# The opening of a two-layer hybrid attention block: modulation by pairs of tiles, and five panels of the first mixer abreast

**Trace summary.** One profiled execution on the slowest core, in us unless ns is written; L12 is line 12 of the kernel. 1 busy time (PEld: TensorE's weight loads), 2 busy tenths in 40 slices (PEclk: granted clock), 3 DMA queues, 4 the chain that ended last, 5 costly groups with the idle time before them and its releaser, 6 DMA issues.

```text
span 2493.0 us, 48205 instructions
## 1 busy us (share of the span) xinstructions
PE 2425.6 (97%) x21704; PEld 1475.6 (59%) x21704; DVE 818.2 (33%) x1729; ACT 600.4 (24%) x1245; POOL 82.8 (3%) x87
## 2 busy tenths in 40 slices
PE   6999999999999999999999999999999999999998
PEld 3554564455555554444444444655757667888887
DVE  2452334253554542121110001433354657421101
ACT  3253323132223311020000001343233333211100
POOL 0000000000100100000000000000000110000000
PEclk9999999999999999999999999999999999999999
DMA  7101111223231434223222223303122112245443
GB/s 288 59 18 68 52 51 51 94 86 132 83 137 65 147 108 161 76 100 103 76 77 79 79 78 121 112 29 108 60 77 71 62 61 70 71 143 169 153 153 108
DMA packets 64396, 238.92 MB, mean 96 GB/s; under 512 B 7008, under 2 KB 8048, under 8 KB 63424
## 3 DMA queue, kind: packets, MB, share of 16 engines
q1 hardware_dynamic: 61824, 220.23, 26.1%
q0 software_dynamic: 2368, 15.61, 1.7%
HBM read 234.76 MB, written 1.05 MB: 95 GB/s over the span
## 4 chain that ended last, share of the span: by engine, by line
PE 94%; DVE 2%; ACT 1%; issue 1%; DMA 1%; SPq 0%; DVEq 0%; ACTq 0%
PE psum L420 92%; PE psum L702 2%; DMA arena<-panels 1%; SPq L2223 0%; DVE arena L1151 0%; ACT arena L744 0%; DVE arena L1422 0%; DVE arena L1424 0%; DVE arena L1407 0%; DVE arena L1718 0%; ACT normed L652 0%; ACT arena L754 0%; DVE arena L1685 0%; DVE arena L1671 0%; DVE softmax_stats L719 0%
## 5 line engine op out<-in xcount | busy, mean ns | idle before, releaser
L420 PE MATMUL psum<-normed,panel_ring 128*128 128x512 f32 (+1 forms) x3136 | 1135.1, 512 | 9.2 <-ACT normed L652 6.1
L420 PEld LDWEIGHTS psum<-normed,panel_ring 128*128 128x128 f32 x3136 | 579.1, 190 | 448.4 <-issue 395.7
L420 PE MATMUL psum<-arena,panel_ring 128*128 128x512 f32 (+1 forms) x1792 | 597.6, 489 | 0.0
L420 PE MATMUL psum<-arena 64*64 64x64 f32 (+6 forms) x13528 | 493.7, 247 | 19.5 <-issue 9.0
L420 PEld LDWEIGHTS psum<-arena 64*64 64x64 f32 (+3 forms) x13528 | 334.5, 137 | 233.0 <-issue 179.1
L420 PEld LDWEIGHTS psum<-arena,panel_ring 128*128 128x128 f32 x1792 | 335.9, 190 | 229.1 <-issue 205.3
L719 DVE TENSOR_REDUCE softmax_stats<-psum 128x1 f32<-128x512 f32 (+1 forms) x144 | 83.7, 600 | 172.6 <-PE psum L420 171.4
L744 ACT ACTIVATE arena<-psum,softmax_stats 128x512 f32<-128x512 f32 (+1 forms) x144 | 87.9, 614 | 211.0 <-PE psum L702 102.3
L1916 DVE TENSOR_TENSOR arena<-arena 128x512 f32<-128x512 f32 (+1 forms) x64 | 35.8, 559 | 298.1 <-ACT arena L1903 298.1
L1792 DVE SCALAR_TENSOR_TENSOR arena<-psum,modulation,arena 128x256 f32<-128x256 f32 x24 | 10.9, 481 | 304.8 <-PE psum L420 304.8
L1903 ACT ACTIVATE arena<-psum 128x512 f32<-128x512 f32 (+1 forms) x64 | 31.5, 492 | 292.7 <-PE psum L420 292.7
(11 more groups left out here) (166 smaller groups left out, 1278.9 us busy)
## 6 DMA issues: line engine op xcount, KB each, us to landing
panel_ring<-panels SPq DMA_DIRECT2D x398, 512.0 KB, 3.5
arena<-panels SPq DMA_DIRECT2D x16, 512.0 KB, 14.7
arena<-small_b POOLq DMA_DIRECT2D x2, 2176.0 KB, 9.7
arena<-bias_d POOLq DMA_DIRECT2D x2, 2048.0 KB, 9.6
arena<-x_t SPq DMA_DIRECT2D x2, 1024.0 KB, 7.3
arena<-x_t POOLq DMA_DIRECT2D x1, 2048.0 KB, 14.3
arena<-const_r POOLq DMA_DIRECT2D x2, 800.0 KB, 6.3
arena<-small_c POOLq DMA_DIRECT2D x2, 768.0 KB, 4.5
```

The costliest lines, as they stand in the source:

```text
L420: return nc.tensor.matmul(out, lhsT, rhs, start=start, stop=stop, skip_group_check=check)
```

**Old kernel.**

| | before |
|---|---|
| median of 3 runs | 2490.64 us (2489.87 to 2491.21) |
| profiled execution, its own time | 2494.77 us |
| its span | 2493.0 us |
| TensorE (PE) busy | 2425.6 us, 97% |
| VectorE (DVE) busy | 818.2 us, 33% |
| ScalarE (ACT) busy | 600.4 us, 24% |
| share of the chain that ended last | PE 94%, DVE 2%, ACT 1%, DMA 1% |
| TensorE waiting for modulation panels, first 125 us | 19.7 us in 3 waits, the longest 15.4 us |

**Reference program.**

```python
mod_lat = (jax.nn.silu(c) @ w_ada[l] + b_ada[l])[:, None, :]
mod_ctx = (jax.nn.silu(c_ctx) @ w_ada[l] + b_ada[l])[None, None, :]
sh1, sc1, gt1, sh2, sc2, gt2 = jnp.split(mod_lat, 6, axis=-1)
# rms_norm(x, g) = x * rsqrt(mean(x * x) + eps) * g;  modulate(h, shift, scale) = h * (1 + scale) + shift
p_l = modulate(rms_norm(x, lp['g_norm1']), sh1, sc1) @ lp['w_in']
p_c = modulate(rms_norm(xc, lp['g_norm1']), csh1, csc1) @ lp['w_in']
a_l, b_l, c_l, d_l, g_l = _split(p_l, (A_IN, B_IN, C_IN, D_IN, GATE_IN))
# mixer A: q (8 heads), k, v (2 heads each) of width 64; q and k get an RMS norm per head, and rope on the latent half
q = rms_norm(q.reshape(b, t, A_HEADS, HEAD_DIM), q_gain)
k = rms_norm(k.reshape(b, t, A_KV_HEADS, HEAD_DIM), k_gain)
```

**Patch.** The 16 early modulation panels are loaded in another order: each group of four now holds the shift and the scale of the same two norm tiles. The transposed rows of a group give two tiles' shift and scale at once, and a count (`opening_modulation`) releases these two tiles. The normalisation is cut after two tiles (`ahead=2`), and the token sums are placed ahead of the first group. ScalarE modulates two tiles per step. Mixer A's five panels in layer 0 are held open in five PSUM banks, and each takes the two tiles that are ready; the next modulation group is placed between. The q and k panels' loads are put between the groups: three after group 0, two after group 1. A's sums of squares, roots, reciprocals and rotations follow in the last round and beside the values' and B's panels. The vectors derived for later stages move from the start to a stage of their own. Layer 1 keeps its order.

```diff
     def stage_ada(l, groups, ..., opening):
-                if l == 0 and g < 4:
+                if opening:
                     four = [early[:, 4 * g + j, :, :] for j in range(4)]
                     e.wait_ge(early_in[g].h, 64)
...
+                    two = slice(2 * g, 2 * g + 2)
+                    bada = vec[:, l, VEC["b_ada"]:VEC["b_ada"] + 16].rearrange("p (a k) -> p a k", a=2)[:, :, two]
+                    cols = ps[:, :P].rearrange("p (a k x) -> p a k x", a=2, k=2)
+                    for a in range(2):
+                        p = nc.vector.tensor_tensor(mod[:, l, 8 * a + 2 * g:8 * a + 2 * g + 2, :], cols[:, a, :, 0:2],
+                                                    bada[:, a, :].unsqueeze(2).broadcast_to([P, 2, 2]), ALU.add)
+                    p.then_inc(turned.freed(turned_of(n)), 1)
+                    turned.wait_freed(e, turned_of(n))
+                    gain = vec[:, l, VEC["g1"] + 2 * g:VEC["g1"] + 2 * g + 2].unsqueeze(2).broadcast_to([P, 2, 2])
+                    p = nc.vector.scalar_tensor_tensor(sc_h[:, l, 0, two, :], mod[:, l, 8 + 2 * g:10 + 2 * g, :], 1.0, gain,
+                                                       ALU.add, ALU.mult)
+                    p.then_inc(opening.h, 1)
+                    if g == 3:
+                        e.wait_ge(opening.h, opening.at(4))
+                        nc.vector.tensor_copy(norm_cols[:, 0:1], eps).then_inc(mod_ready.h, 1)
+                        e.wait_ge(mod_ready.h, mod_ready.at(1))
+                    yield
+                    continue
...
     def stage_squares(name, acc, bank, base, zeroed):
-            e.wait_ge(small_in.h, small_in.at(32))
-            nc.scalar.activation(norm_cols[:, 0:1], eps, ACT.Sqrt)
+            e.wait_ge(zeroed.h, zeroed.at(1))
+            nc.scalar.activation(norm_cols[:, 0:1], csil_wide[:, 0, 31:32], ACT.Sqrt)
...
     def stage_scale(..., ahead=KT):
                     nc.vector.tensor_tensor(h[:, k, tok], x[:, k, tok], psum[:, bank, :n], ALU.mult).then_inc(scaled.h, 1)
+                if k + 1 == ahead < KT:
+                    yield
...
     def stage_modulate(..., opening=None):
-            e.wait_ge(mod_ready.h, mod_ready.at(4 * l + (3 if which else 1)))
+            if not opening:
+                e.wait_ge(mod_ready.h, mod_ready.at(4 * l + (3 if which else 1)))
             for k in range(KT):
+                if opening and k % 2 == 0:
+                    e.wait_ge(opening.h, opening.at(k // 2 + 1))
                 e.wait_ge(scaled.h, scaled.at(k + 1))
...
+                if opening and k % 2 == 1:
+                    yield
...
     def stage_a(l, at, ready, loadable, turned, scaled=None):
+                                (("proj", [0, 1, 2, 5, 4] if scaled else [0, 1, 2], 5), ("sums", [3], 5), ("rots", [4], 5),
+                             ("values", [1] if scaled else [5], 1)))
...
+        def sum_squares(e, s):
+            e.wait_ge(squared.h, squared.at(s + 1))
+            ps = sums.take(e)
+            mm(ps[:, :n_of[s]], blk, sq[:, s % 2, :n_of[s]], True, True).then_inc(sums.full.h, 1)
+
+        def rotate(e, s):
+            e.wait_ge(normed.h, normed.at(s + 1))
+            ps = rots.take(e)
+            mm(ps[:, :SEQ], consts[:, T_PA:T_PA + P], tile[s][:, -SEQ:], True, True).then_inc(rots.full.h, 1)
+
+        def pe_abreast(e):
+            parts = []
+            for two in range(KT // 2):
+                for s in range(5):
+                    if two == 0:
+                        ps = proj.take(e)
+                        w, slot_in, n_in = stream.take(l, P_A + (s + 4) % 5)
+                        e.wait_ge(slot_in.h, n_in)
+                        if s == 4:
+                            e.wait_ge(scaled.h, scaled.at(KT))
+                        parts.append((ps, w))
+                    ps, w = parts[s]
+                    for k in (2 * two, 2 * two + 1):
+                        if s == 0:
+                            e.wait_ge(ready.h, ready.at(k + 1))
+                        p = mm(ps, w[:, k, :], h[:, k, :], k == 0, k == KT - 1)
+                        if k == KT - 2:
+                            p.then_inc(panels_begun.h, 1)
+                        if k == KT - 1:
+                            p.then_inc(proj.full.h, 1)
+                    if two == KT // 2 - 1 and 1 <= s <= 3:
+                        sum_squares(e, s - 1)
+                    yield
+            e.wait_ge(proj.free.h, proj.free.at(2))
+            for i, _ in enumerate(panel_tm(e, vb, l, P_A + 5)):
+                if i == 4:
+                    sum_squares(e, 3)
+                    e.wait_ge(consts_t_in.h, consts_t_in.at(16 * (l + 1)))
+                    e.wait_ge(proj.free.h, proj.free.at(5))
+                if i in (4, 7):
+                    rotate(e, i // 7)
+                yield
+            sum_squares(e, 4)
+            for s in (2, 3, 4):
+                rotate(e, s)
+                yield
+
+        def evacuate(e, s):
+            if s >= 2:
+                e.wait_ge(sums.full.h, sums.full.at(s - 1))
+            ps = proj.arrived(e)
+            nc.scalar.activation(sq[:, s % 2, :n_of[s]], ps[:, :n_of[s]], ACT.Square).then_inc(squared.h, 1)
+            nc.scalar.activation(tile[s], ps[:, :n_of[s]], ACT.Copy).then_inc(proj.free.h, 1)
+
+        def root(e, s):
+            ps = sums.arrived(e)
+            if s >= 2:
+                e.wait_ge(normed.h, normed.at(s - 1))
+            nc.scalar.activation(tmp[:, s % 2, :n_of[s]], ps[:, :n_of[s]], ACT.Sqrt, bias=eps, scale=1.0 / HD).then_inc(sums.free.h, 1)
+
+        def act_abreast(e):
...
+            yield from idle(15)
+            for s in range(5):
+                evacuate(e, s)
+                if s in (1, 2):
+                    root(e, s - 1)
+                yield
+            yield from idle(2)
+            root(e, 2)
+            yield from idle(3)
+            root(e, 3)
+            yield from idle(2)
+            ps = vb.arrived(e)
+            nc.scalar.activation(v.rearrange("p a b -> p (a b)"), ps, ACT.Copy).then_inc(vb.free.h, 1)
+            yield
+            root(e, 4)
+            yield
+            yield
+            yield
...
+        def dve_abreast(e):
+            yield from idle(16)
+            normalise(e, 0)
+            yield
+            normalise(e, 1)
+            yield from idle(7)
+            turn(e, 0)
+            normalise(e, 2)
+            yield from idle(3)
+            turn(e, 1)
+            normalise(e, 3)
+            yield
+            turn(e, 2)
+            normalise(e, 4)
+            yield
+            turn(e, 3)
+            yield
+            turn(e, 4)
...
-    place(stage_start())
-    squares = stage_squares("x", rstd0, 0, start_sums)
-    first = stage_ada(0, range(0, 4), ROW3, TURN3)
-    place(squares, 1)
-    place(first, 5)
+    stage, padded = stage_start()
+    place(stage)
+    opening = sem("opening_modulation")
+    squares = stage_squares("x", rstd0, 4, start_sums, padded)
+    first = stage_ada(0, range(0, 4), ROW3, TURN3, opening)
     place(squares)
-    stage, scaled = stage_scale("norm1_0", 0, full_row, 0, start_sums)
+    stage, first_scaled = stage_scale("norm1_0", 0, full_row, 4, start_sums, ahead=2)
     place(stage, 1)
-    place(first, 5)
+    place(first, 3)
+    place(stage, 1)
+    place(first, 2)
+    first_norm, ready = stage_modulate("norm1_0", 0, 0, full_row, first_scaled, opening)
+    place(first_norm, 1)
     place(stage)
-    place(first)
-    stage, ready = stage_modulate("norm1_0", 0, 0, full_row, scaled)
-    place(stage)
+    place(stage_derive())
...
-        place(stage, 8)
-        for late in behind:
-            place(late)
-        place(stage, 40)
-        for _ in range(2):
-            place(b_stage, 8)
-            place(stage, 1)
-        place(b_stage, 9)
+        if l == 0:
+            for _ in range(3):
+                place(stage, 3)
+                place(first, 4)
+                place(stage, 1)
+                place(first, 1)
+                place(first_norm, 1)
+                place(stage, 1)
+            place(stage, 13)
+            for _ in range(3):
+                place(b_stage, 8)
+                place(stage, 1)
+            place(b_stage, 1)
+        else:
+            place(stage, 8)
+            for late in behind:
+                place(late)
+            place(stage, 40)
+            for _ in range(2):
+                place(b_stage, 8)
+                place(stage, 1)
+            place(b_stage, 9)
...
-                eng.dma_start(early[:, n, :, :], panels[0, P_ADA + n].rearrange("p (k m) -> p k m", k=KT)).then_inc(early_in[n // 4].h, 16)
+                which = 8 * (n % 4 // 2) + 2 * (n // 4) + n % 2
+                eng.dma_start(early[:, n, :, :], panels[0, P_ADA + which].rearrange("p (k m) -> p k m", k=KT)).then_inc(early_in[n // 4].h, 16)
+                for slot in {3: (0, 1, 2), 7: (3, 4)}.get(n, ()):
+                    l, i = stream.order[slot]
```

(86 more changed lines are left out.)

**Forecast.** Loads were taken to bound the kernel until 37.5 us, then TensorE. Equal work at 24 + 6.8 + about 1 = 31.8 us, against 37.5 + 2.8 = 40.3, saves 8.5 us: 2482.2 us predicted, range 2479.5 to 2486.8.

**After the run.** The kernel needs nearly the same time, 0.17% less.

The changed kernel takes 2488.78 us as the median of 20 runs, the kernel before 2494.33 us as that of 20 runs. The ratio, taken over all of these runs, is 0.9983 (95% interval 0.9975 to 0.9991): 4.2 us less, between 2.2 and 6.2 (the two medians alone are 5.6 us apart). That is half of the 8.4 us forecast (2490.64 to 2482.2), 2488.78 us lies above the range of 2479.5 to 2486.8, and 0.17% lies inside the "within 0.2%" that had a chance of 0.11. The three runs of the kernel before that were shown ahead of the prediction are among its twenty, and their median lay 3.7 us lower, so the ratio is compared here and not the absolute time.

The account below looks back on a forecast made before the run.

Parts of the forecast that it names:

- within 0.2%: Whole kernel: the outcome that its time changes by at most 0.2%, chance 0.11; faster by more had 0.86, slower 0.03.
- the forecast for the opening: Start of layer 0: equal work of mixer A done at 31.8 us against 40.3 before, 8.5 us less.
- I estimate the first product for A near 24 us: Opening: first modulation group, landed at 15.45 us, releases two norm tiles; A starts near 24 us instead of 37.51.
- A's first products at full rate: Opening, TensorE: ten products of A are priced at 8.8 us, with no slow-clock charge in the new order.
- The sum: Opening: 24 + 6.8 + about 1 us of gaps = 31.8, against 37.5 + 2.8 = 40.3 before.
- a short fall: TensorE's clock in the new order: a short fall would take 3 us of the gain back.
- The strongest case against the change: Clock falls before 24 us, stays at half for 20 us (10 lost), late evacuations cost 2 more: 2494 us.
- the mechanism: Opening: TensorE does three remaining groups between A's products, each later group landing while it works on the previous tile pair.
- the size of the rest: Within A's work: three groups (1.95 us each) with transpositions (0.3 each), 6.8 us, plus about 1 us of small gaps.
- what the old order lost by its clock: A's first products before the change: 23 records took 12.90 us; the slow clock costs about 2.8 us.
- the tail: End of A: denser for VectorE, five reciprocals close together, but little waiting expected as B's panels stand between the rotations.
- The forecast's loading times: Opening loads: a group plus one to three panels takes 5.1 to 8 us, against 8.8 us for ten products.

**Why the prediction was only half right.**

- **Main cause of the shortfall: TensorE's clock, in two stretches at its lower level of 1.2 GHz.** The change makes the token sums and the spreading of the norm TensorE's first work, and this first work ran at half pace: in the profiled execution the sums took 3.5 us and the spreading 2.08. The clock was up for the transposition at 24.13 us and fell again at about 26.9, behind TensorE's 1.73 us wait for the first modulated tile, so that A's first twelve records took 7.08 us. With idle products ahead of the first work and in the one wait before A, the same steps took 1.9, 1.16 and 5.45 us, and A's attention started at 100.28 instead of 105.86 us. These 5.58 us are more than the 3.6 us between the forecast for the opening (8.5) and what it gave (4.88): with idle products in the changed kernel alone the opening gives 110.74 - 100.28 = 10.5 us, as A's first product then comes at 22.24 us and not at the 24 that I had estimated. The times over many runs agree: with the idle products the kernel took 0.9951 (0.9937 to 0.9964) of the kernel before, with the change alone 0.9983 (0.9975 to 0.9991). With idle products in both orders the openings were 8.5 us apart (108.82 and 100.28), but there the filler also held one group of the old order up by about 1 us.
- **The clock's moments differed between two executions of the same program.** The changed kernel, profiled twice, started A's attention at 105.86 and 102.89 us. In the second execution the clock was up before the spreading (1.16 us) and did not fall under A (5.45 us for the twelve records); nearly all of the 3 us is that. Over many runs the gain was 4.2 us (2.2 to 6.2). The Trainium skill, TensorE: Matmul & The Clock Gate, section "What's actually happening", says that the default state is throttled, that activity releases the throttle, and that the moment of release varies from run to run. The traces agree: the first work of the changed kernel ran at half pace in both executions, and the rise came before 20.66 us in one and after 22.7 us in the other.
- **The step that failed: "I estimate the first product for A near 24 us".** It came at 26.20 us, 2.2 us late. The estimate had some 1.8 us to spare (22.24 us at full rate), but no term for the lower clock, which took 3.96 (in the second execution A's first product came at 24.85 us). That the miss was only 2.2 us is luck: two errors of opposite sign. The kernel before ran its sums (0.95 and 1.03 us) and its spreading (1.06) at full rate behind a whole modulation group; in the new order they are TensorE's first work.
- **The second miss: A's first products at full rate.** The sum took the clock's fall as something that only the old order pays (2.8 us) and named a short fall in the new one at 3 us, outside the sum. It came, and cost 1.6 us in the profiled execution: twelve records took 7.08 us, against 5.45 when the clock stayed up. The strongest case against the change had the clock fall at the gap before A and stay low for 20 us. The fall was there, but the granted clock was back at 1.00 by 31 us.
- **Right: the mechanism.** Products of A are done while later groups land, and for this their panels must be loaded between the groups. With the five panels loaded last, TensorE waited 10.17 us for a panel, A's attention started at 113.30 instead of 105.86 us, and the kernel was at 1.0022 (1.0006 to 1.0037) of the kernel before.
- **Right: the size of the rest.** The sum charged 6.8 us for three groups and transpositions and 1 us for gaps within A's work. From A's first product to its attention TensorE needed 78.04 us at full rate, against 73.23 before including the 2.8 us that the slow stretch cost there. 78.04 - 73.23 + 2.8 is 7.6, near the 7.8 forecast.
- **Partly right: what the old order lost by its clock.** The size of 2.8 us (23 records in 12.90 us) held, but the clock was not all of its cause. With idle products in the waits of the kernel before and the clock up under A, the first 32 records of A took 1.98 us less and the attention started 1.92 us earlier; the other 0.9 us stayed, because the first panel also waited for ScalarE's modulation at 1.0 us a tile. The sum needed only the total.
- **Right: the tail.** VectorE was busy for 9.21 us of the ten from 80 us on, but TensorE's waits up to 125 us list no reciprocal. That B's panels between the rotations are the reason was not tried. No load was waited for. The forecast's loading times had a slip that cost nothing: at the some 5.1 us that separate two groups of four panels, a group plus three panels is about 9 us and not 8.

**What to carry to other kernels.**

When work moves towards the start, price every step that now runs before TensorE's first dense stretch at the lower clock, and look for a wait of one or two microseconds just before that stretch: here the slow clock took 5.6 us in one execution and 2.6 in another (105.86 and 102.89 against 100.28). Compare a row's duration with that of the same row at full rate: twice as long means the lower level, even where the granted clock of the window says 1.00, as it did here in the thin work. Overlap needs loads in the order of use: the same schedule with the panels loaded last was slower than no overlap. And if TensorE has nothing to do before the first data, idle products there cost nothing as long as they end before the data come: the changed kernel with them and the filled wait took 2482.32 us, 0.9951 of the kernel before, while 20 in place of 18 of them held the first sums up from 14.74 to 15.31 us.

**What I had not expected of the hardware.**

- With group 0 ahead of the sums TensorE worked at half pace, apart from short waits, from 15.89 to about 34.3 us: A's first twelve records took 8.34 us, with their weight loads 0.85 us apart up to 33.73 and 0.43 from 34.51 on. The row of that run for one microsecond in it shows a granted clock of 1.00:

```profile
30.00:31.00 1.00, 1.00 (x2) 0.34 (x1) 1.00 (x6) 0.00 (x0) 0.00 (x0) 1.00 1.04 414
```

  The Trainium skill, TensorE: Matmul & The Clock Gate, section "Seeing it yourself", warns that clock events in a trace were observed to be unreliable. This run agrees: the low level at the start of a kernel shows in durations alone, in the kernel before too, where group 0 took 3.64 us and group 2 took 1.95.
- TensorE's first work, thin products one behind the other, ran at half pace from 14.53 to beyond 22.7 us in one execution of the changed kernel and from 14.47 to about 20.7 in the other. With idle products from 3.8 us on, the sums and the group right behind them ran at full rate in all three kernels that had them.
- With idle products at the start alone the clock fell again near 23 us, 2 us after the last thin step (20.99), just behind TensorE's 1.74 us wait for the first modulated tile. In the changed kernel it fell near 26.9 us, behind the same wait. In a second execution of the changed kernel, with the same wait, it did not fall. Which of the two happens is not settled by these runs.
